# Two attention rounds that begin with a projection half: a streaming encoder layer on one core

## The diff under test

Four edits, all in TensorE's list and its table. `AB_ROUND` gives round 13 the halves 5 and 6, round 14 half 7, round 15 half 8, and the last round the halves 9 to 11. In rounds 12 and 14 of every window the first half of the round is done ahead of the scores (`LEADS`); where that was the round's only half, none is left behind the weight transposes. In window 3 the same two rounds lead with a gate half; round 12 has a second one, which stays behind the weight transposes, round 14 has none. In the last round the six key and query transposes stand in two groups of three, behind the halves 9 and 10, in place of three groups of two. No instruction is added or removed, and no DMA is moved.

```diff
-            AB_ROUND = {9: (0, 1), 10: (2,), 11: (3,), 12: (4,), 13: (5,), 14: (6,), 15: (7,), 16: (8, 9, 10, 11)}
+            AB_ROUND = {9: (0, 1), 10: (2,), 11: (3,), 12: (4,), 13: (5, 6), 14: (7,), 15: (8,), 16: (9, 10, 11)}
+            LEADS = (12, 14)
...
                     for r in range(NR - 1):
                         halves = halves_of(p, r)
+                        if r in LEADS:
+                            half_(p, halves[0])
+                            halves = halves[1:]
                         if r < len(ROUNDS):
                             scores(p, r)
...
                         for u in units_of(r - 2):
                             w_transposes(p, u)
-                        half_(p, halves[-1])
+                        for h in halves[-1:]:
+                            half_(p, h)
...
                         if x < len(halves) - 1:
-                            for n in (2 * x, 2 * x + 1):
+                            for n in (3 * x, 3 * x + 1, 3 * x + 2):
                                 qk_transposes(p + 1, n)
```

## What the kernel has to compute

```python
h = rmsnorm(x, norm1_g)
q, k, v, glu_a, glu_b, g_attn, g_conv = split(h @ w_in + b_in)
q, k = rmsnorm(q, q_norm_g), rmsnorm(k, k_norm_g)      # 8 heads of 64
z = q @ k.T / 8                                        # keys s < query t only
between = reverse_cumsum(log_sigmoid(-z)) - log_sigmoid(-z)
a = (exp(log_sigmoid(z) + between) @ v) @ w_attn_out   # stick-breaking attention
u = glu_a * sigmoid(glu_b)                             # then a causal convolution, width 31
x = x + (sigmoid(g_attn) * a + sigmoid(g_conv) * c) @ w_out
...
```

## Baseline

| | us |
|---|---|
| median of three runs | 1633.7 |
| lowest, highest | 1631.02, 1637.44 |
| profiled execution, its own time | 1633.97 |
| span of the profiled execution | 1632.2 |

### One profiled run, no edit

How to read it: one execution, slowest core, us unless ns; L and a number is a source line. 1 busy time by engine, 2 the same in 40 slices (tenths; PEclk the granted TensorE clock), 3 DMA queues, 4 the chain that set the end, 5 groups by cost and what they waited for, 6 DMA issues and landing times. The chain is left out here.

```text
span 1632.2 us, 26098 instructions
## 1 busy us (share of the span) xinstructions
PE 1575.7 (97%) x10338; PEld 1456.4 (89%) x10338; DVE 1168.7 (72%) x1418; ACT 673.3 (41%) x1459; POOL 98.9 (6%) x78
## 2 busy tenths in 40 slices
PE   6999999999999999999999999999999998999997
PEld 6998888887988999999988999999999997788886
DVE  5579889799798225355549998888888886464555
ACT  5546446446445234311125333333333333353443
POOL 0000000000000113333221000000000000000000
PEclk9999999999999999999999999999999999999999
DMA  6330320400422522632333122222222224856563
GB/s 192 87 85 1 96 81 20 132 27 25 122 69 86 192 81 72 241 109 86 97 118 111 40 74 65 73 68 80 80 80 80 80 84 154 287 192 225 176 216 133
DMA packets 176813, 176.21 MB, mean 108 GB/s; under 512 B 13019, under 2 KB 144831, under 8 KB 176696
## 3 DMA queue, kind: packets, MB, share of 16 engines
q1 hardware_dynamic: 176696, 174.60, 33.8%
HBM read 135.35 MB, written 39.21 MB: 107 GB/s over the span
## 5 line engine op out<-in xcount | busy, mean ns | idle before, releaser
L2417 PE MATMUL bank<-whi,gk 128*128 128x512 f32 x748 | 236.2, 391 | 2.7 <-DVE gk L2260 2.4
L2395 PE MATMUL bank<-ops_T,whi 128*128 128x256 f32 (+1 forms) x1216 | 230.2, 288 | 1.5 <-ACT snap L2060 1.5
L2395 PEld LDWEIGHTS bank<-ops_T,whi 128*128 128x128 f32 x1216 | 190.0, 188 | 1.7 <-issue 1.7
L2395 PE MATMUL bank<-ops_T,wlo 128*128 128x256 f32 (+1 forms) x608 | 174.0, 286 | 0.0
L2395 PE MATMUL bank<-ops_B,whi 128*128 128x288 f32 (+1 forms) x912 | 172.8, 288 | 0.0
L2417 PEld LDWEIGHTS bank<-whi,gk 128*128 128x128 f32 x748 | 140.4, 188 | 35.0 <-DVE gk L2260 5.2
L846 DVE SCALAR_TENSOR_TENSOR c_sb<-u,dww,c_sb 128x1118 f32<-128x1118 f32 x120 | 165.7, 1381 | 2.6
L2256 DVE TENSOR_TENSOR wlo<-wraw,whi 128x1024 fp32r<-128x1024 f32 x66 | 80.8, 1224 | 116.0 <-ACT whi L2100 116.0
L2417 PE MATMUL bank<-wlo,gk 128*128 128x512 f32 x396 | 154.3, 390 | 0.0
L2395 PEld LDWEIGHTS bank<-ops_B,whi 128*128 128x128 f32 x912 | 142.5, 188 | 0.0
L2395 PE MATMUL bank<-ops_B,wlo 128*128 128x256 f32 x456 | 130.5, 286 | 0.0
(11 more groups left out here) (261 smaller groups left out, 3657.5 us busy)
## 6 DMA issues: line engine op xcount, KB each, us to landing
wraw<-in_w_down SPq DMA_DIRECT2D x132, 256.0 KB, 3.0
wraw<-in_w_in SPq DMA_DIRECT2D x30, 512.0 KB, 4.9
wraw<-in_w_up SPq DMA_DIRECT2D x44, 256.0 KB, 4.1
wraw_odd<-in_w_up SPq DMA_DIRECT2D x44, 256.0 KB, 3.9
scr_g<-cvv SPq DMA_DIRECT2D x22, 512.0 KB, 2.7
graw<-scr_g SPq DMA_DIRECT2D x44, 192.0 KB, 3.5
scr_gate<-gst SPq DMA_DIRECT2D x11, 544.0 KB, 4.3
gch<-scr_gate SPq DMA_DIRECT2D x16, 368.0 KB, 3.7
```

What stands on the lines that cost most here:

```text
L2395: mm = pe.matmul(psum[:, 2 * r + chunk, 0:c1_ - c0], wt[:, ws], y[:, part, k, c0:c1_], start=(first and k == 0 and n == 0), stop=(k == 3 a ...
L2417: mm = pe.matmul(out[:, :], y, w[:, s, cols], start=(k == 0 and x == 0), stop=(k == NF - 1 and x == len(passes) - 1))
```

## Timing with the edit

The kernel now needs 1.5% more time.

The changed kernel takes 1657.9 us, the median of four runs (1652.37 to 1662.24), against 1633.95 us for the kernel before in the same set. The ratio is 1.0146, with a 95% interval of 1.0114 to 1.0177. A second set of four runs, taken with the experiments, gave 1655.76 us and 1.0127 (1.0111 to 1.0142). The forecast was 1659. The profiled execution took 1657.01 us, its span was 1655.2 us and its mean granted clock 0.993. In the code after, the lines from the edit on stand one lower than before.

A forecast was written before the change was run, and what follows sets the result against it. TensorE, busy 97% of the span, was taken to bound the kernel, so only waits count. Waits of 18.4 us plus 6.5 us of clock falls added 24.9 us to 1633.97, giving 1659 us, range 1648 to 1667.

The forecast's parts named there:

- first rival: All of the attention: waits come as costed but the clock never falls, 1652 us; chance 0.20.
- A: Round 12's head, windows 0 to 2: leading half 4 waits for ScalarE's sigmoid, holding the scores; +1.38 us.
- B: Round 12, half 4's old place: TensorE stands 1.90 us before key transposes, for ScalarE's evacuation.
- E: Round 14, half 6's old place: TensorE stands before round 15's outputs for the evacuated weights; +1.67 us.
- C: Round 13 gets a second half: costs TensorE nothing, but VectorE gets its next weights later.
- D: Round 14's head: leading half waits for nothing and fills the stand before the scores; -0.78 us.
- F: Last round, windows 0 to 2: third transpose job of each three waits for the first's evacuation; +0.8 us.
- G: VectorE at window 0's end: its later work delays the next window's first half; +1.2 us, nothing in windows 1, 2.
- H: TensorE's clock falls to half behind some new stands, 1.47 us each; 2.17 us per window 0 to 2, 6.5 us.
- The second (falls everywhere): Clock falls behind A, B and E in windows 0 to 2 and both window 3 stands; 1668.5 us, chance 0.10.
- The third (given back early in the next windows): Early in next windows, TensorE finds VectorE ready; up to 6.1 us go, 1653 us; chance 0.10.
- The fourth (the other side): Round 12's head: half 4 finds its bank empty, leads fill the stands, 1.5 us per window; 1628 us, chance 0.05.

The follow-up runs named there:

- the early sigmoid: The changed kernel with ScalarE's first GLU sigmoid taken out of its bank in round 10 instead of 11; 1645.82 us, 1.0065 of the kernel before.
- The covering experiment: The changed kernel with the outputs of rounds 12 and 14 moved behind the weight transposes; 1647.71 us, 1.0084 of the kernel before.

## Afterwards

### Why the prediction was right, and which term was mis-sized

The sign, the range and the mechanism of the waits held; the clock's term did not. The two medians, 1657.9 and 1655.8, lie between the forecast (1659: waits and clock) and its first rival (1652: waits alone), the first near the forecast, the second midway. Against the kernel before in the same set they are 24.0 and 21.4 us more, where 24.9 was forecast. By its own steps:

- **A was right** (+1.45 against 1.38), by the mechanism given: released by the sigmoid, 2.16 us of stand, and the early sigmoid removes it. The sigmoid itself did not move (162.89 before, 162.91 after), so both ends of the stand could be read in advance.
- **B and E were right** (+1.90 and +1.65 against 1.90 and 1.67). The covering experiment shows the mechanism: other work at the same place removes both stands. (B's working takes 1.12 us for the two evacuations where its row has 1.10; the term does not change by it.)
- **C was right.** On TensorE the second half of round 13 cost nothing of its own; VectorE stood for 5.41 us instead, ahead of the weights of round 13.
- **D** was -1.03 against -0.78 in window 0: the prediction took the bracket, and from start to start the step is 0.25 longer. The direction and the place are shown by the lead of round 14 alone.
- **F and G** were +1.03 and +0.75 against 0.8 and 1.2, nearly the same sum, 1.8 against 2.0. VectorE's last `a_evac` sets where window 0 ends, so what F takes more, G takes less.
- **Window 3** grew by 2.07 against 2.27. Its leading gate half stands 1.42 us for the gate product's evacuation (row 522.08), as said.
- **The sum of the waits**, 18.4, measured 18.8 in the first execution (20.44 less 1.6 for its fall). Of these, 0.9 lie ahead of round 12, which the prediction did not cost; from the end of round 11 on it is 18.0, by windows 5.9, 4.8, 5.2 and 2.1 where 6.2, 5.0, 5.0 and 2.3 were worked out. The prediction named it as a sign of being wrong if a window grew by less than some 5 us. Window 1 grew by 4.24 from start to start and by 4.78 from the end of round 11, so it falls short of that by a little.
- **H was mis-sized**: 6.5 us predicted, 1.6 in the first execution and about 4.3 in the second. The step that failed is "I take a fall behind A [...] and half of one (0.7) behind B". A fall behind A came in 2 of 12 windows, behind B in 5 of 12, so three windows lose some 3 x (2/12 + 5/12) x 1.4 = 2.5 us on average. The argument from the nearest row, 2.31 us with a fall, took one row for a rule. That A, longer and with a dense half behind it, is the greater risk is not borne out, though 2 and 5 of 12 are too few to say that B is. Neither the length nor a dense half behind the stand decides it alone: stands of about A's length for VectorE, with dense halves behind them, fell in 17 of 25 cases. What does decide is not shown. The price of one fall, 1.47, was right. That the forecast came so near the first set is luck: its profiled execution had 4.9 us less of H than forecast and 2.6 us more in the remainder, which the change does not touch.

**The rivals.** The first (the clock never falls, 1652 us) is refuted by the rows of 0.50, but by its number it is as near to the second set as the forecast. The Trainium skill ("TensorE: Matmul & The Clock Gate", section "HAM oscillation — how this bites in real kernels") gives a longer gap as the condition, by which there would have been no fall; falls behind stands of 1.75 and 2.1 us decide against that here. The second (falls everywhere) is refuted: no fall behind E. The third (given back early in the next windows) did not happen: the projection's waits for VectorE went from 4.6 us to 5.6 in the first execution, less in window 1 (2.31 to 2.01) and more in window 2, and to 4.2 in the second. That fits the argument against it, that VectorE's work there moves along with the window before; the loads themselves were not traced. (Its price counted one clock fall there, where the kernel before has two.) The fourth (the other side) fails on its stated condition, a sigmoid that ends by 161.4; the early sigmoid makes that condition true, and with the covers of B and E and the values' loads it does win, 6.8 us. That this is near the rival's price of 6 us says little: it took covers and loads that the rival did not name, and window 3 gained 0.69 us where the rival has 1.5.

### What to carry to other kernels

Cost a moved piece of work at both ends: what it now waits for, with everything behind it in the list, and what it hid at its old place. Here the two places left (+1.90 and +1.65) cost more than the waits aimed at (0.73 and 0.78). Before work is put ahead of something, look up when its own inputs and its bank come free; if that is later than the moment at which the engine runs dry, the lead only moves the stand and makes it longer. And when a wait has been removed, look at the next one in the list before counting the gain: here it was the values' DMA, which had shown in single windows and stood in three of them once the evacuation waits were gone, and the gain came with its removal.

### What was not expected of the hardware

Whether the granted clock falls behind a stand is not decided by its length alone in these runs. Stands of 1.75 us before the key transposes had a fall in 5 of 12 cases, stands of 2.13 to 2.55 us before half 4 in 2 of 12, and stands of 1.75 to 2.32 us before the projections early in windows 1 and 2 in 17 of 25. The longest of all, 2.55 us, had none. The same stand in the same window of the same kernel fell in one execution and not in the other (A in window 0 of the changed kernel, 2.16 and 2.13 us: 1.00 behind it in the first, 0.50 in the second). What else decides is open.
